# Hybrid encoder block with a mixture of experts: x laid out by column blocks, half of it lent to one slab of w_down

**Profile.** The page is one execution under the profiler, slowest core; times in us unless marked ns, Lnnn a source line. Parts: engine busy times, 40 slices in busy tenths (PEclk is TensorE's granted clock), DMA queues, the critical chain, the costliest instruction groups (busy, mean ns, idle before and its releaser), DMA issues.

```text
span 698.8 us, 7380 instructions
## 1 busy us (share of the span) xinstructions
PE 649.3 (93%) x3104; PEld 357.2 (51%) x3104; DVE 225.4 (32%) x373; ACT 143.4 (21%) x216; POOL 11.9 (2%) x12
## 2 busy tenths in 40 slices
PE   9999999999999999999999999999798899979792
PEld 8878889887778543333443334453232344323231
DVE  4554547355555521211331121241030133004024
ACT  4473435344443000100100000000010010000034
POOL 0000000001100000000000000000000000000002
PEclk9999999999999999999999999999999999999998
DMA  9999751155956799999999999999999999999993
GB/s 321 297 387 337 271 181 61 60 183 219 377 184 255 276 423 421 421 419 423 420 422 420 423 420 423 420 422 421 419 422 423 421 419 420 423 422 421 415 363 132
DMA packets 53541, 244.65 MB, mean 350 GB/s; under 512 B 6784, under 2 KB 9216, under 8 KB 29824
## 3 DMA queue, kind: packets, MB, share of 16 engines
q1 hardware_dynamic: 53360, 244.05, 87.5%
q10 hardware_dynamic: 144, 0.07, 0.1%
HBM read 242.01 MB, written 2.10 MB: 349 GB/s over the span
## 4 chain that ended last, share of the span: by engine, by line
PE 72%; SPq 12%; DMA 9%; DVE 4%; ACT 2%; issue 1%; ACTq 0%; DVEq 0%
PE bank L709 23%; SPq L416 12%; PE bank L736 9%; PE bank L477 8%; PE bank L479 8%; PE bank L478 8%; DMA slot<-in_w_up 4%; DMA slot<-in_w_down 4%; PE bank L672 2%; PE bank L754 2%; PE bank L762 2%; PE bank L674 2%; PE bank L763 1%; PE bank L564 1%; PE bank L573 1%
## 5 line engine op out<-in xcount | busy, mean ns | idle before, releaser
L709 PE MATMUL bank<-slot,picked 128*64 128x512 f32 x1024 | 230.1, 597 | 8.6 <-DMA slot<-in_w_up 4.8
L709 PEld LDWEIGHTS bank<-slot,picked 128*64 128x64 f32 x1024 | 71.0, 137 | 142.2 <-issue 139.3
L736 PE MATMUL bank<-slot,act_cols 128*64 128x512 f32 x448 | 99.4, 595 | 12.5 <-DMA slot<-in_w_down 9.8
L1216 DVE TENSOR_TENSOR w_lo<-slot,w_hi 128x1024 fp32r<-128x1024 f32 x63 | 79.7, 1266 | 83.7 <-ACT w_hi L942 83.4
L477 PE MATMUL bank<-w_hi,tr_hi 128*128 128x512 f32 x252 | 99.9, 397 | 1.2 <-DVE w_lo L1216 1.2
L479 PE MATMUL bank<-w_hi,tr_lo 128*128 128x512 f32 x252 | 98.7, 392 | 0.0
L478 PE MATMUL bank<-w_lo,tr_hi 128*128 128x512 f32 x252 | 98.5, 391 | 0.0
L942 ACT CAST w_hi<-slot 128x1024 fp32r<-128x1024 f32 x63 | 65.9, 1048 | 93.9 <-PE bank L479 91.7
L736 PEld LDWEIGHTS bank<-slot,act_cols 128*64 128x64 f32 x448 | 32.5, 137 | 74.7 <-issue 70.6
L1432 DVE TENSOR_TENSOR xs<-bank,xs 128x512 f32<-128x512 f32 x64 | 41.2, 685 | 74.3 <-PE bank L763 74.3
L477 PEld LDWEIGHTS bank<-w_hi,tr_hi 128*128 128x128 f32 x252 | 47.3, 188 | 16.1 <-DVE w_lo L1216 3.3
(11 more groups left out here) (152 smaller groups left out, 374.4 us busy)
## 6 DMA issues: line engine op xcount, KB each, us to landing
slot<-in_w_gate SPq DMA_DIRECT2D x64, 1024.0 KB, 22.4
slot<-in_w_up SPq DMA_DIRECT2D x64, 1024.0 KB, 23.6
slot<-in_w_down SPq DMA_DIRECT2D x64, 1024.0 KB, 22.3
slot<-in_w_out SPq DMA_DIRECT2D x16, 1024.0 KB, 5.1
slot<-in_w_in SPq DMA_DIRECT2D x15, 1024.0 KB, 11.4
xs<-in_x SPq DMA_DIRECT2D x4, 512.0 KB, 8.2
out_y<-slot SPq DMA_DIRECT2D x4, 512.0 KB, 4.4
slot<-in_pool_windows SPq DMA_DIRECT2D x1, 1024.0 KB, 10.5
```

The source lines that it names most:

```text
L709: last = nc.tensor.matmul(bank[which][e * CAP:(e + 1) * CAP, :], picked[:, kk, at:at + CAP], slot[slabs[e]][:, k * BLK:(k + 1) * BLK], sta ...
L736: last = nc.tensor.matmul(bank[2 + n][e * CAP:(e + 1) * CAP, :], act_cols[:, c, e * CAP:(e + 1) * CAP], slot[slabs[e]][:, n * BLK:(n + 1) ...
L1216: nc.vector.tensor_tensor(w_lo[:, h], slot[j % MIX_SLOTS][:, h * HALF:(h + 1) * HALF], w_hi[:, h].bitcast(f32), ALU.subtract).then_inc(lo_ ...
```

**Timings so far.**

| | before |
|---|---|
| median of 3 runs | 699.36 us (699.23 to 701.95) |
| the profiled execution's own time | 700.58 us |
| its span in the profile | 698.8 us |
| PE busy | 649.3 us, 93% |
| DVE busy | 225.4 us, 32% |
| ACT busy | 143.4 us, 21% |
| POOL busy | 11.9 us, 2% |
| mean rate of the transfers | 350 GB/s |
| chain that ended last | PE 72%, the queue's own issues (SPq) 12%, DMA 9%, DVE 4% |

**Reference program.**

```python
# x: (1, 256, 2048) float32; 16 experts in 4 groups, expert width 512
h = rmsnorm(x, g_mix)
u = h @ w_in                                  # pooling half and Fourier half
mixed = concat(pool(u[:, :1024]) , fourier(u[:, 1024:]))
x = x + mixed @ w_out
h2 = rmsnorm(x, g_ffn)
# top-1 group, then top-2 experts in it; combine has their weights
a = einsum('nd,edf->nef', h2, w_gate)
v = einsum('nd,edf->nef', h2, w_up)
act = silu(a) * v * combine[:, :, None]
x = x + einsum('nef,efd->nd', act, w_down)
y = rmsnorm(x, g_final)
```

**Patch.**

`xs` is laid out as (partition, block, tile, column) instead of (partition, tile, column), so that its blocks 0 and 1 are one contiguous stretch of 8 KB a partition. Once they have been turned, squared and split, that stretch takes the slab (0, `DOWN`), the first of w_down, as a slot that is used once. This slab is issued fifth instead of in its place in the ring. As the slab overwrites the two blocks, the first pair's sums for them are `bank + snap_hi`, and a second operation adds the low part `snap_near`. All other readers of `xs` address the new layout.

```diff
-        xs = sb("xs", [P, TC, D])
+        xs = sb("xs", [P, NB, TC, BLK])
...
+        slot.append(xs[:, 0:NB // 2].rearrange("p b t n -> p (b t n)"))
...
-        ONCE = {(0, DOWN - 1): SLOTS - 1, (0, PAIR_SLABS - 2): SLOTS - 2}
+        ONCE = {(0, DOWN - 1): SLOTS - 1, (0, PAIR_SLABS - 2): SLOTS - 2, (0, DOWN): SLOTS}
...
-        loads = ring[:len(RING)] + [(0, PAIR_SLABS - 2), (0, DOWN - 1)] + ring[len(RING):]
+        loads = ring[:LATE_SLOTS] + [(0, DOWN)] + ring[LATE_SLOTS:len(RING)] + [(0, PAIR_SLABS - 2), (0, DOWN - 1)] + ring[len(RING):]
...
-                sp.dma_start(xs[:, :, g * BLK:(g + 1) * BLK],
+                sp.dma_start(xs[:, g],
                              x.rearrange("(t p) n -> p t n", p=P)[:, :, g * BLK:(g + 1) * BLK]).then_inc(x_in[g], 16)
...
             for pair, k in loads:
                 s, turn = home[pair, k], turn_of[pair, k]
+                if s == SLOTS:
+                    for read in (x2_turned, x2_squares, snapped, snapped_lo):
+                        sp.wait_ge(read, TC * NB // 2)
...
-                cols = xs[:, t, n * BLK:(n + 1) * BLK]
+                cols = xs[:, n, t]
                 return nc.vector.tensor_tensor(cols, src[:, :], cols, ALU.add)
...
+            def by_chunks(m):
+
+                return m.rearrange("p (c k) -> p k c", k=KPB)
+
             def sums_out(pair, n):
 
                 for t in range(TC):
-                    sum_out(pair, n, t)
+                    if pair or n >= NB // 2:
+                        sum_out(pair, n, t)
+                        continue
+                    src, free = filled(("sum", pair, n, t))
+                    chunks = slice(n * KPB, (n + 1) * KPB)
+                    nc.vector.tensor_tensor(by_chunks(xs[:, n, t]), by_chunks(src[:, :]),
+                                            snap_hi[:, t, chunks].bitcast(f32), ALU.add).then_inc(free, 1)
+                    dve.wait_ge(free, order[("sum", pair, n, t)] // 2 + 1)
+                    nc.vector.tensor_tensor(by_chunks(xs[:, n, t]), by_chunks(xs[:, n, t]),
+                                            snap_near[:, t, chunks].bitcast(f32), ALU.add)
```

More of the change, by code:

```diff
@@ L178, in build @@
         real = u[:, 1, :].rearrange("p (h n) -> p h n", h=HEADS)
-        slot_full = [sem(f"slot_full{i}") for i in range(SLOTS)]
-        slot_free = [sem(f"slot_free{i}") for i in range(SLOTS)]
+        slot_full = [sem(f"slot_full{i}") for i in range(SLOTS + 1)]
+        slot_free = [sem(f"slot_free{i}") for i in range(SLOTS + 1)]
         x_in = [sem(f"x_in{i}") for i in range(NB)]
@@ L309, in build @@
         REACH = SEQ // 2 + max(WINDOWS) // 2
-        LOADED = [16 * 2 * NB * NB // MIX_SLOTS] * MIX_SLOTS + [32, 16, 16, 16] + [0] * LATE_SLOTS
+        LOADED = [16 * 2 * NB * NB // MIX_SLOTS] * MIX_SLOTS + [32, 16, 16, 16] + [0] * (LATE_SLOTS + 1)
         FIRST = [*range(MIX_SLOTS, SLOTS - LATE_SLOTS), *range(MIX_SLOTS), *range(SLOTS - LATE_SLOTS, SLOTS)]
@@ L328, in build @@
         turn_of.update({name: 0 for name in ONCE})
-        loads = ring[:len(RING)] + [(0, PAIR_SLABS - 2), (0, DOWN - 1)] + ring[len(RING):]
-        spent = [list(home.values()).count(s) for s in range(SLOTS)]
+        loads = ring[:LATE_SLOTS] + [(0, DOWN)] + ring[LATE_SLOTS:len(RING)] + [(0, PAIR_SLABS - 2), (0, DOWN - 1)] + ring[len(RING):]
+        spent = [list(home.values()).count(s) for s in range(SLOTS + 1)]
         assert len(set(stream)) == SLABS
@@ L461, in turn_x @@
                     for t in range(TC):
-                        src = xs[:, t, g * BLK:(g + 1) * BLK].rearrange("p (c k) -> p k c", k=KPB)[:, k]
+                        src = xs[:, g, t].rearrange("p (c k) -> p k c", k=KPB)[:, k]
                         dst = bank[4 + (g % 2) * 2 + k // 2][:, (k % 2) * SEQ + t * P:(k % 2) * SEQ + (t + 1) * P]
@@ L583, in turn_x2 @@
                     for k in range(KPB):
-                        src = xs[:, t, b * BLK:(b + 1) * BLK].rearrange("p (c k) -> p k c", k=KPB)[:, k]
+                        src = xs[:, b, t].rearrange("p (c k) -> p k c", k=KPB)[:, k]
                         last = nc.tensor.transpose(bank[4 + t][:, k * P:(k + 1) * P], src, ident)
@@ L967, in _ @@
                     if b == 1 and g < TC:
-                        nc.scalar.activation(mid[:, g].rearrange("p h n -> p (h n)"), xs[:, g], ACT.Square,
+                        nc.scalar.activation(mid[:, g].rearrange("p h n -> p (h n)").rearrange("p (b n) -> p b n", b=NB), xs[:, :, g], ACT.Square,
                                              accum_out=ssq[:, g, 0:1]).then_inc(squares, 1)
@@ L1014, in square_block @@
                         act.wait_ge(x2_squares, TC * b + t)
-                    nc.scalar.activation(junk[:], xs[:, t, b * BLK:(b + 1) * BLK], ACT.Square,
+                    nc.scalar.activation(junk[:], xs[:, b, t], ACT.Square,
                                          accum_out=ssq[:, t, b:b + 1]).then_inc(x2_squares, 1)
@@ L1050, in square @@
             def square(t, n):
-                return nc.scalar.activation(junk[:], xs[:, t, n * BLK:(n + 1) * BLK], ACT.Square,
+                return nc.scalar.activation(junk[:], xs[:, n, t], ACT.Square,
                                             accum_out=ssq[:, t, n:n + 1])
@@ L1173, in _ @@
                     nc.gpsimd.tensor_tensor(snap_near[:, t, b * KPB:(b + 1) * KPB],
-                                            xs[:, t, b * BLK:(b + 1) * BLK].rearrange("p (c k) -> p k c", k=KPB),
+                                            xs[:, b, t].rearrange("p (c k) -> p k c", k=KPB),
                                             snap_hi[:, t, b * KPB:(b + 1) * KPB].bitcast(f32),
@@ L1189, in _ @@
                     cols = slice(n * BLK, (n + 1) * BLK)
-                    nc.gpsimd.tensor_tensor(y[t][:, cols], xs[:, t, cols], gfin[:, cols], ALU.mult).then_inc(scaled, 1)
+                    nc.gpsimd.tensor_tensor(y[t][:, cols], xs[:, n, t], gfin[:, cols], ALU.mult).then_inc(scaled, 1)
         @block.vector
@@ L1315, in x2_block @@
                         dve.wait_ge(half_used, HALVES + 2 * NB * (b + 1))
-                    cols = xs[:, t, b * BLK:(b + 1) * BLK]
+                    cols = xs[:, b, t]
                     nc.vector.tensor_tensor(cols, bank[2 * (b % 2) + t][:, :], cols, ALU.add).then_inc(x2_out, 1)
@@ L1323, in snap_block @@
                     nc.vector.tensor_copy(snap_hi[:, t, b * KPB:(b + 1) * KPB],
-                                          xs[:, t, b * BLK:(b + 1) * BLK].rearrange("p (c k) -> p k c", k=KPB)).then_inc(snapped, 1)
+                                          xs[:, b, t].rearrange("p (c k) -> p k c", k=KPB)).then_inc(snapped, 1)
             for b in range(NB):
@@ L1559, in last_out @@
                 cols = slice(D // 2, D)
-                nc.vector.scalar_tensor_tensor(out=y[t][:, cols], in0=xs[:, t, cols], scalar=rinv[:, t:t + 1],
-                                               in1=gfin[:, cols], op0=ALU.mult, op1=ALU.mult).then_inc(y_dve, 1)
+                halves = "p (b n) -> p b n"
+                nc.vector.scalar_tensor_tensor(out=y[t][:, cols].rearrange(halves, b=NB // 2), in0=xs[:, NB // 2:, t],
+                                               scalar=rinv[:, t:t + 1], in1=gfin[:, cols].rearrange(halves, b=NB // 2),
+                                               op0=ALU.mult, op1=ALU.mult).then_inc(y_dve, 1)
             def last_add(n):
```

**Forecast.** The prediction took weight transfers to bound the kernel from about 241 us on. From 699.36 us it took 2.49 for one slab moved earlier and added 0.1, giving 697.0 us, with a range of 695.6 to 699.6.

**After the run.**

| | before | after |
|---|---|---|
| median | 699.36 us | 713.81 us (713.13 to 715.25, 4 runs) |
| ratio to before | | 1.02, 95% interval 1.0172 to 1.0229 |
| the profiled execution's own time | 700.58 us | 714.23 us |
| its span in the profile | 698.8 us | 712.4 us |
| PE busy | 649.3 us | 652.3 us |

A forecast was written before the change was run, and what follows sets the result against it.

The forecast's parts named there:

- The transfers bound the kernel from 241 us on, so the end is their start plus what is left: From about 241 us to the last weights: transfers at 396, then 421 GB/s set the end; TensorE waits more and more.
- The new slab waits for GpSimd's low parts, to 184 us, and those behind it catch up: Slab issue: about 5 MB queued behind, 12 us of transfers, fits idle DMA from 190 us, 9.8 us in 20 us.
- The catching up: From 190 us: delayed slabs, about 5 MB, use idle DMA, 9.8 us in 20 us, and the next 10 us alike.
- The start of the full stretch doesn't move: Near 241 us: TensorE's first selected rows set when transfers start to run full, so the change leaves it in place.
- One slab less in the full stretch is worth 2.49 us: After 241 us: 1.05 MB of w_down moved earlier, at 421 GB/s, brings every later landing and the last wait 2.49 us forward.
- Eight strided operations of 1.1 us may hold TensorE's sums back by 1 to 2 us, off the path: First pair's sums near 297 us: VectorE takes 6 us more, but loaded slabs are in stock, so no cost to the end.
- The strongest way to slower: late slots break the stream, 702.9 us: Held-back sums free slots late; stream breaks for VectorE's 6 us against 2.5 gained; slower by over 0.5% given 0.06.

**Why the prediction was wrong.**

The prediction said 697.0 us. The kernel took 713.81 us, against 699.36 before, and the cause is one wait. The lent slab is issued fifth in an in-order queue, and its buffer number, 16, also meets a test meant for slots 12 to 15, so it waits for the last matmul of w_out. The queue stood on that event for 36.1 us by the trace, until 220.2 us, and the transfers ran at 1 GB/s from 190.5 to 220.3 us where they had run at 180 GB/s. From 150 to 250 us 6.05 MB less were moved, 14.4 us at the 421 GB/s of the rest. With that one wait added to the old kernel and nothing else, it took 714.06 us. With the test narrowed so that it skips the lent slab, the changed kernel took 700.43 us beside 700.33 for the old one.

Point by point:

- *The transfers bound the kernel from 241 us on, so the end is their start plus what is left.* Right, and it sized the loss: bytes missing at 250 us give 14.4 of the 14.45 us.
- *The new slab waits for GpSimd's low parts, to 184 us, and those behind it catch up.* This is the step that failed. The wait for the low parts is there, but it isn't the last: ScalarE's squares hold the slab to 187 us, which is harmless, and the `elif` further down to 220.3 us. The prediction read the added lines and not the branches that the new index would take. The catching up, taken by itself, was right: with the late wait gone the slab was issued at 186.94 us and the stretch 190 to 220 us moved 277 GB/s instead of 179.
- *The start of the full stretch doesn't move.* Wrong as it happened: the transfers were full from about 222 us, since the lent slab and the eight for slots 0 to 7 had piled up behind the wait. That couldn't make good what the stretch before had left out.
- *One slab less in the full stretch is worth 2.49 us.* This term failed too, and would have missed without the late wait as well. In the changed kernel it didn't show: 13 loads with free slots stood behind the event, the transfers had enough to do from then on, and the old kernel with the wait alone, and 16 slots, took the same within the noise. Without the late wait the slab did come early (0.87 MB ahead at 245 us, of 1.05 MB), but the gain was 0.6 us by the ratio, between 1.6 faster and 0.4 slower, and none by the medians. The prediction let the lead last to the end; it shrank from 0.80 to 0.21 MB between 300 and 315 us, where the rate fell to 381 GB/s from 420.
- *Eight strided operations of 1.1 us may hold TensorE's sums back by 1 to 2 us, off the path.* The size was right (1.12 and 1.10 us; 1.1 us of extra wait). Alone, with nothing lent, the sums and the layout cost nothing that shows (700.73 beside 700.33 us). Beside the lent slab they probably took part of its lead, by one profiled execution each: with the late wait gone and the four second operations, the low adds, left out as well, the kernel ran 1.4 us faster than the old one (0.35 to 2.5), and the lead at 315 us was 0.56 MB instead of 0.21. The times of the two runs overlap, so this isn't shown by them. The other part of the loss, about 0.25 MB, may be the 14 slots of the ring once the lent one is spent: the eight slabs of w_down around 300 us were issued no earlier than in the old kernel, since the queue waited for TensorE to read their slots. No run tested that alone.
- *The strongest way to slower: late slots break the stream, 702.9 us.* The time did end on that side, but by another way and four times as far from the old time (14.45 us where it had 3.5); the stream didn't break after 241 us.

The trace shows a wait as belonging to the issuing side: SyncE's instruction at line 419 waited while the DMA share was 0.00, and no load behind it was issued before 220.31 us. The Trainium skill, DMA: Bandwidth & Descriptors, section "Anatomy of one DMA — SWDGE (gpsimd) path", states it so: "DMA engines do not wait on semaphores — any semaphore wait happens on the issuing sequencer before dispatch". The trace agrees, here on a queue of SyncE.

**What to carry to other kernels.**

When a buffer or an index is added at the end of a list, follow it through every range test that it will meet; a test with an open end (`s >= SLOTS - LATE_SLOTS`) takes it in without a line of the diff. A wait in an in-order queue is priced by the bytes that it holds back, and where the transfers run full to the end, as here, nothing makes them up later: one slab moved to the place behind those that it held took the same wait from 14 us to nothing. And an extra buffer is worth its size over the rate only if the transfers run short for want of a buffer at that moment and the lead survives until the end; check each later stretch for a rate under the full one.

**What the runs showed of the hardware.**

- The DMA share doesn't show a rate that falls: from 300 to 315 us it was 0.99 at 381 GB/s and 1.01 at 420 GB/s. Go by the rate.
- A VectorE add of 128x512 float32 took 1.10 to 1.12 us where its output in `xs` and one of its inputs step by 16 bytes, and 0.69 us where all is contiguous. One stepping operand was enough: the subtraction that fills `snap_far` reads `xs` in these steps, has its other two operands contiguous, and took 1.10 us. The changed kernel (ns min/median/max, first and last start):

```profile
L1492 DVE TENSOR_TENSOR snap_far<-xs,snap_hi x4: 1086/1099/1104, 234.1 to 240.8; 128x512 fp32r<-128x512 f32 x4
L1483 DVE TENSOR_TENSOR xs<-bank,snap_hi x4: 1087/1122/1145, 290.6 to 297.5; 128x512 f32<-128x512 f32 x4
L1486 DVE TENSOR_TENSOR xs<-xs,snap_near x4: 1093/1102/1115, 291.8 to 298.6; 128x512 f32<-128x512 f32 x4
L1436 DVE TENSOR_TENSOR xs<-bank,xs x4: 680/686/692, 301.1 to 306.4; 128x512 f32<-128x512 f32 x4
```

  The Trainium skill, SBUF — State Buffer, section "Specifications (TRN2)", gives SBUF 16-byte cachelines and says that each crossing to a new line pays a penalty. The measured ratio of 1.6 agrees with its direction.
- In the changed kernel the granted clock fell to 0.50, the lower level of 1.2 GHz, from 230 to 233 us, in the first gathers. Before that came the router's chain, in which TensorE waited for VectorE and ran only small matmuls (1.10 of 2 us busy from 226 to 228 us). That chain alone doesn't explain the fall: the old kernel went through the same (0.98 of 2 us busy from 226 to 228 us) at 1.00, and with the lent slab issued later the clock was at 0.50 from 224 to 227 us already, so the cause stays open. It cost nothing that shows in the end: the old kernel with the wait alone was at 1.00 from 220 to 240 us and took 714.06 us, since the transfers set the end in both.
